# Moving a convolution's layer norm to tokens on partitions, and some work and loads ahead of it

## The edit

It changes where the norm's statistics lie, which engines compute them, and where several loads and pieces of work stand in the programs. The sums become matmuls with the data as stationary operand and a mean pattern of 4 columns, so that tokens lie on partitions; VectorE forms the variance on 128x4, GpSimd raises it to the power -0.5, VectorE widens mean and reciprocal deviation to 128x128, TensorE transposes both back (in fp32, through bank 7) and VectorE copies them. ScalarE's moments and square root are gone. The first three convolution units stand after the last three gate products. `T` is built in steps 22 to 37 of stage 1 instead of 6 to 21; its table, the query columns and the gate columns of the input weights are loaded five to ten steps later; `ropeq` gets memory of its own beside `krotT` and is loaded with block 24; `wk` and `wv` are loaded after the halo is placed. The last segment's transposes are a unit of their own ("N") in the attention's list.

```diff
-    phase_mean = cpat[:, 36:164]
+    phase_mean = cpat[:, 36:164].rearrange("p (f c) -> p f c", c=32)[:, :, 0]
...
+            if b == 24:
+                e.dma_start(ropeq[64:128, :, :]..., ropeq_d.ap()).then_inc(s_ropeq, 16)
...
         e.wait_ge(s_pcv, 17)
-        e.dma_start(ropeq[64:128, :, :]..., ropeq_d.ap()).then_inc(s_ropeq, 16)
...
+    def pool_root(e, s):
+        e.wait_ge(s_var, s + 1 if s < 3 else 5)
...
+        e.tensor_tensor(lns[:, 8:12], lns[:, 4:8], mhalf[:, 0:1].broadcast_to([128, 4]), ALU.pow).then_inc(s_lrs, 1)
...
-        e.dma_start(wtab[:], wtab_d.ap(), ...).then_inc(s_wtab, 16)
...
-            if t == 4:
+            if t == 9:
+                e.dma_start(wtab[:], wtab_d.ap(), ...).then_inc(s_wtab, 16)
+            if t == 10:
                 e.dma_start(win[:, :, 1024:1408], ...).then_inc(s_wq, 16)
-            if 6 <= t < 14:
-                e.dma_start(win[:, t - 6, 0:1024], ...).then_inc(s_wglu, 16)
+            if 11 <= t < 19:
+                e.dma_start(win[:, t - 11, 0:1024], ...).then_inc(s_wglu, 16)
...
                 mm.then_inc(s_pglu, 1)
+                if m >= 17:
+                    pe_conv_unit(e, m - 17)
...
-                mm = e.matmul(ps[:, 6, c0:c0 + 128], phase_mean, full[:, (4 * s + g // 4) % 6, g % 4, :], ...)
+                mm = e.matmul(ps[:, 6, c0:c0 + 4], full[:, (4 * s + g // 4) % 6, g % 4, :], phase_mean, ...)
...
+    def pe_turn(e, s):
+        e.wait_ge(s_wm, s + 1 if s < 3 else 5)
+        e.wait_ge(s_wr, s + 1)
+        for z in range(2):
+            mm = e.transpose(ps[:, 7, 132 * z:132 * z + 128], wide[:, z, :], identf[:])
...
+        for x in range(3, 17):
+            pe_conv_unit(e, x)
...
-        act_moments(e, 0)
         act_square_unit(e, 6)
-        act_root(e, 0)
         act_swish(e, 0)
...
                 act_swish(e, 2)
-                act_moments(e, 3)
-                act_root(e, 3)
...
-            if 6 <= t < 22:
-                e.tensor_tensor(T[:, t - 6, :, :], ...).then_inc(s_T, 1)
+            if 22 <= t < 38:
+                e.tensor_tensor(T[:, t - 22, :, :], ...).then_inc(s_T, 1)
...
+        e.tensor_copy(wide[:, 0, :]..., ps[:, 6, 0:4].unsqueeze(2).broadcast_to([128, 4, 32])).then_inc(s_wm, 1)
+        e.tensor_tensor(lns[:, 0:4], ps[:, 6, 0:4], wide[:, 0, 0:128:32], ALU.mult).then_inc(s_v1, 1)
+        e.scalar_tensor_tensor(lns[:, 4:8], ps[:, 6, 4:8], EPS, lns[:, 0:4], ALU.add, ALU.subtract).then_inc(s_var, 1)
...
+        return e.tensor_copy(mr[:, :, 0:w], ps[:, 7, 0:264]...[:, :, 0:w])
...
-        e.reciprocal(cstat[:, 2, 0:w], cstat[:, 1, 0:w]).then_inc(s_rs, 1)
-            e.tensor_tensor(y, y, cstat[:, 0, 0:w]..., ALU.subtract).then_inc(s_t1, 1)
+            e.tensor_tensor(y, y, mr[:, 0, 0:w]..., ALU.subtract).then_inc(s_t1, 1)
```

More of the change, by code:

```diff
@@ L105, in build @@
     cpat = A.up("cpat", [128, 164], BF)
+    identf = A.up("identf", [128, 128])
     chan_eye = cpat[:, 0:32]
     phase_col = cpat[:, 32:36]
-    phase_mean = cpat[:, 36:164]
+    phase_mean = cpat[:, 36:164].rearrange("p (f c) -> p f c", c=32)[:, :, 0]
     vecs = A.up("vecs", [128, NV])
@@ L126, in build @@
     ckvnT = A.up("ckvnT", [128, 2, NK], BF)
+    mark_krot = A.lo
     krotT = A.up("krotT", [32, NK], BF)
+    A.lo = mark_krot
+    ropeq = A.up("ropeq", [128, 4, SEGW])
     cqnT = A.up("cqnT", [128, 3, NOWN], BF)
@@ L160, in build @@
     xts += [A.up("xt%d" % (3 + i), [128, D]) for i in range(2)]
+    uTh = A.up("uTh", [128, 4, 128], BF)
     NX = len(xts)
@@ L181, in build @@
     ysh = A.up("ysh", [128, 16, 4], BF)
-    cstat = A.up("cstat", [128, 3, 132])
+    lns = A.up("lns", [128, 12])
+    lnh = A.up("lnh", [4, 12])
+    wide = A.up("wide", [128, 2, 128])
+    wideh = A.up("wideh", [4, 2, 128])
+    mr = A.up("mr", [128, 2, 132])
     A.lo = mark1 + 24288
@@ L304, in build @@
     STAT_AFTER = {5: 0, 9: 1, 12: 2}
+    TURN_AFTER = {7: 0, 11: 1, 14: 2}
     s_ysp = sem("conv_squared_pool")
@@ L319, in build @@
     s_pstat = sem("ln_sums")
[L320 to L324, removed]
+    s_v1 = sem("ln_mean_squared")
+    s_var = sem("ln_variance")
+    s_wm = sem("ln_mean_widened")
+    s_lrs = sem("ln_rstd")
+    s_lrh = sem("ln_halo_rstd")
+    s_wr = sem("ln_rstd_widened")
+    s_pex = sem("ln_turned")
+    s_mr = sem("ln_turned_copied")
+    s_idf = sem("ident_widened")
     s_t1 = sem("ln_centred")
@@ L382, in evictions @@
     def evictions(un):
-        return 1 if un[0] in ("V", "S") or (un[0] == "Q" and un[2] < 0) else 2 if un[0] == "K" else 3
+        return 1 if un[0] in ("V", "S", "N") or (un[0] == "Q" and un[2] < 0) else 2 if un[0] == "K" else 3
     def spread(us, extra):
@@ L435, in build @@
     for u, un in enumerate(U3):
-        if un[0] in ("K", "V", "Q", "S"):
+        if un[0] in ("K", "V", "Q", "S", "N"):
             nprod_at[u] = len(nprod_at) + 1
@@ L443, in build @@
                 kv_at3[u] = len(kv_at3) + 1
-            for key in [] if un[0] == "S" else ([(un[0], un[1], un[2])] if un[0] != "V" else [("V", un[1], bi) for bi in un[2]]):
+            for key in [] if un[0] in ("S", "N") else ([(un[0], un[1], un[2])] if un[0] != "V" else [("V", un[1], bi) for bi in un[2]]):
                 supply_of[key] = u
@@ L548, in sp_program @@
                 e.dma_start(vecs[:], vecs_d.ap()).then_inc(s_vecs, 16)
+            if b == 24:
+                e.dma_start(ropeq[64:128, :, :].rearrange("p k c -> p (k c)"), ropeq_d.ap()).then_inc(s_ropeq, 16)
             if b == 5:
@@ L629, in sp_program @@
             e.wait_ge(s_out[i], 16 * (8 + i))
+    def pool_root(e, s):
+        e.wait_ge(s_var, s + 1 if s < 3 else 5)
+        if s == 3:
+            e.tensor_tensor(lnh[:, 8:12], lnh[:, 4:8], mhalf[0:4, 0:1].broadcast_to([4, 4]), ALU.pow).then_inc(s_lrh, 1)
+            e.wait_ge(s_lrh, 1)
+        e.tensor_tensor(lns[:, 8:12], lns[:, 4:8], mhalf[:, 0:1].broadcast_to([128, 4]), ALU.pow).then_inc(s_lrs, 1)
+        e.wait_ge(s_lrs, s + 1)
     def pool_program(e):
@@ L659, in pool_program @@
             e.dma_start(wuq[:, kc, :], wuq_d.ap()[:, kc, :], max_dma_last_dim=8192).then_inc(s_w3, 16)
+        e.wait_ge(s_relh, 16 * 64)
         for kc in range(2):
@@ L665, in pool_program @@
         for x, (s, v) in enumerate(CU):
+            if x - 1 in STAT_AFTER:
+                pool_root(e, STAT_AFTER[x - 1])
             if v >= 0 and 4 * s + v >= 6:
@@ L679, in pool_program @@
         nw = 0
-        for u in sorted(list(q_at3) + [s_at[s] - 10.5 for s in s_at] + [s_at[3] + 2.5]):
+        for u in sorted(list(q_at3) + [s_at[s] - 10.5 for s in s_at] + [s_at[3] + 2.5, min(gidx) + 0.25]):
+            if u == min(gidx) + 0.25:
+                pool_root(e, 3)
+                continue
             if u == s_at[3] + 2.5:
@@ L826, in pe_stage1, with pe_conv_unit @@
                 mm.then_inc(s_ptr, 1)
+    def pe_conv_unit(e, x):
+        s, v = CU[x]
+        if x == 0:
+            e.wait_ge(s_nT, n_act(NB1))
+            e.wait_ge(s_nTb, n_dve(NB1))
+            e.wait_ge(s_relh, 16 * 64)
+        if x == 2:
+            e.wait_ge(s_latT, NU1)
+        if x == 4:
+            e.wait_ge(s_lat, NU1)
+        if v == 0:
+            e.wait_ge(s_rel[s], 16 * 16)
+        if s == 0:
+            e.wait_ge(s_T, 4 * v + 4)
+        if x >= 5:
+            e.wait_ge(s_y, x - 4)
+        if v < 0:
+            for g in range(16):
+                for m in range(1, 9):
+                    mm = e.matmul(ps[:, x % 5, g * 4:g * 4 + 4], T[:, g, 4 * m:4 * m + 4, :].rearrange("p a b -> p (a b)"), R[:, g, :, m - 1],
+                                  start=(g == 0 and m == 1), stop=(m == 8), skip_group_check=True)
+        else:
+            for gi in range(4):
+                g = 4 * v + gi
+                for m in range(9):
+                    mm = e.matmul(ps[:, x % 5, gi * 128:gi * 128 + 128], T[:, g, 4 * m:4 * m + 4, :].rearrange("p a b -> p (a b)"), R[:, g, s, m:m + 128],
+                                  start=(gi == 0 and m == 0), stop=(m == 8), skip_group_check=True)
+        mm.then_inc(s_pcv, 1)
     def pe_stats(e, s):
@@ L833, in pe_stats @@
         if s >= 1:
-            e.wait_ge(s_m2a, s)
-            e.wait_ge(s_var, 2 * s)
-        for (c0, full, halo) in ((0, ybf, ybh), (256, ysq, ysh)):
+            e.wait_ge(s_wm, s)
+            e.wait_ge(s_var, s)
+        for (c0, full, halo) in ((0, ybf, ybh), (4, ysq, ysh)):
             for g in range(16):
-                mm = e.matmul(ps[:, 6, c0:c0 + 128], phase_mean, full[:, (4 * s + g // 4) % 6, g % 4, :], start=(c0 == 0 and g == 0), stop=(g == 15), skip_group_check=True)
+                mm = e.matmul(ps[:, 6, c0:c0 + 4], full[:, (4 * s + g // 4) % 6, g % 4, :], phase_mean, start=(c0 == 0 and g == 0), stop=(g == 15), skip_group_check=True)
@@ L839, in pe_stats @@
             if s == 3:
                 for g in range(16):
-                    mm = e.matmul(ps[:, 6, c0 + 128:c0 + 132], phase_mean, halo[:, g, :], start=False, stop=(g == 15), skip_group_check=True)
```

(112 more changed lines are left out.)

28 lines of the change are left out of this document (4 added, 24 removed).

## What the kernel has to compute

```python
n = rms_norm(h, mix_norm_g)
z = n @ w_in                       # [512 value | 512 gate | 384 c_q | 256 c_kv | 32 k_r]
a, gate, c_q, c_kv, k_r = jnp.split(z, [...], axis=-1)
u = a * jax.nn.sigmoid(gate)
u = causal_depthwise_conv(u, conv_w, conv_b)                 # width 31, 512 channels
u = jax.nn.silu(layer_norm(u, conv_ln_g, conv_ln_b))         # over the 512 channels
q = rms_norm(c_q) @ w_uq; kv = rms_norm(c_kv) @ w_ukv        # 8 heads, rotary on 32 dims
o = block_causal_attention(qf, kf, v, chunk_id)
h = h + concat(rms_norm(u), rms_norm(o)) @ w_out
h = h + (silu(g) * val) @ w_ffn_down                         # gated MLP, conv of width 3
```

## Where the time went without the edit

| | before |
|---|---|
| median of two runs | 1229.68 us |
| the profiled execution's own time | 1212.71 us |
| its span on the slowest core | 1211.0 us |
| TensorE matmul busy | 1069.3 us (88%) |
| VectorE busy | 685.1 us (57%) |
| ScalarE busy | 742.1 us (61%) |
| GpSimd busy | 363.0 us (30%) |
| bytes moved | 88.52 MB |

### Profiler output for the unedited kernel

How to read it: one execution, slowest core, us unless ns; L and a number is a source line. 1 busy time by engine, 2 the same in 40 slices (tenths; PEclk the granted TensorE clock), 3 DMA queues, 4 the chain that set the end, 5 groups by cost and what they waited for, 6 DMA issues and landing times.

```text
span 1211.0 us, 26643 instructions; the slowest of 8 cores (1206.7 to 1211.0 us)
## 1 busy us (share of the span) xinstructions
PE 1069.3 (88%) x9006; PEld 589.0 (49%) x9114; DVE 685.1 (57%) x1184; ACT 742.1 (61%) x1193; POOL 363.0 (30%) x463
## 2 busy tenths in 40 slices
PE   3658999945788889889998998999999999999997
PEld 2436554943454555555554444444444444444443
DVE  3996553455255544544212997888888888823222
ACT  4666653366887789888996897555555555411111
POOL 3876432321020341423200221343333333300000
PEclk9889999976899999999998999999999999999999
DMA  9943215221111111111060772233333232223332
GB/s 238 207 128 110 69 4 86 63 53 14 14 13 14 14 10 28 54 29 37 2 141 19 221 216 77 53 53 55 63 65 54 54 53 36 70 70 105 118 118 95
DMA packets 92019, 88.52 MB, mean 73 GB/s; under 512 B 66320, under 2 KB 69392, under 8 KB 91628
## 3 DMA queue, kind: packets, MB, share of 16 engines
q1 hardware_dynamic: 81168, 64.58, 19.5%
q0 software_dynamic: 10720, 22.24, 11.6%
HBM read 86.84 MB, written 16.78 MB: 86 GB/s over the span
## 4 chain that ended last, share of the span: by engine, by line
PE 63%; SPq 13%; DVE 8%; issue 7%; DMA 3%; ACT 3%; POOL 2%; DVEq 0%; POOLq 0%; ACTq 0%
PE ps L1050 25%; PE ps L1074 12%; SPq L577 11%; PE ps L962 6%; PE ps L989 4%; PE ps L813 3%; PE ps L790 2%; PE ps L792 2%; PE ps L866 2%; SPq L582 2%; DMA win<-win 2%; DVE h L1547 1%; DMA ropeq<-ropeq 1%; ACT R L1169 1%; SPq L586 1%
## 5 line engine op out<-in xcount | busy, mean ns | idle before, releaser
L1227 ACT ACTIVATE PT<-ps 128x1024 bf16<-128x1024 f32 x320 | 296.7, 1041 | 44.7 <-PE ps L962 42.6
L1050 PE MATMUL ps<-nT,wup 128*128 128x512 bf16 x1374 | 306.2, 380 | 4.9 <-DVE acc L1570 2.9
L1050 PEld LDWEIGHTS ps<-nT,wup 128*128 128x128 bf16 x1408 | 135.2, 97 | 166.1 <-issue 5.6
L1279 ACT ACTIVATE acc<-ps,vecs 128x512 f32<-128x512 f32 x176 | 127.3, 774 | 136.4 <-PE ps L1050 136.4
L962 PE MATMUL ps<-QT,KT 96*128 96x512 bf16 (+6 forms) x672 | 189.8, 370 | 3.2 <-ACT PT L1227 0.4
L989 PEld LDWEIGHTS ps<-Vt,PT 128*128 128x128 bf16 (+1 forms) x2496 | 111.9, 98 | 106.6 <-issue 71.9
L989 PE MATMUL ps<-Vt,PT 128*128 128x65 bf16 (+1 forms) x2496 | 132.5, 195 | 30.9 <-ACT PT L1227 14.4
L1568 DVE SCALAR_TENSOR_TENSOR acc<-ps,vecs,acc 128x510 f32<-128x510 f32 x176 | 131.0, 744 | 43.1 <-ACT acc L1279 43.0
L748 POOL TENSOR_TENSOR actT<-sg,acc 128x510 bf16<-128x510 f32 x88 | 95.7, 1087 | 197.9 <-ACT sg L1286 195.9
L1074 PE MATMUL ps<-wdn,actT 128*128 128x512 bf16 x690 | 151.4, 379 | 0.7
L1570 DVE SCALAR_TENSOR_TENSOR acc<-ps,vecs,acc 128x510 f32<-128x510 f32 x176 | 131.7, 748 | 18.3
(11 more groups left out here) (178 smaller groups left out, 1445.3 us busy)
## 6 DMA issues: line engine op xcount, KB each, us to landing
xt<-xw SPq DMA_DIRECT2D x32, 512.0 KB, 3.9
wup<-wup POOLq DMA_DIRECT2D x22, 512.0 KB, 6.6
xt<-xp SPq DMA_DIRECT2D x16, 512.0 KB, 9.3
h_spill<-h SPq DMA_DIRECT2D x64, 128.0 KB, 2.4
h1r<-h_spill SPq DMA_DIRECT2D x16, 512.0 KB, 4.7
out<-outs SPq DMA_DIRECT2D x15, 512.0 KB, 3.0
wdn<-wdn POOLq DMA_DIRECT2D x22, 256.0 KB, 7.3
swT<-R SPq DMA_DIRECT2D x256, 8.0 KB, 1.8
```

The lines of the kernel that those rows point to most:

```text
L1050: mm = e.matmul(ps[:, b0 + z, :], wups[j % 4][:, kc, z * 128:(z + 1) * 128], nT2[:, kc, k, 0:SEG], start=(kc == 0), stop=(kc == 7))
L1227: e.activation(PTs[g % 3][:nk, 0:w], ps[:nk, b0:b0 + 2, :].rearrange("p b c -> p (b c)")[:, 0:w], AF.Exp, scale=SCALE).then_inc(s_exp, 1)
L1279: e.activation(accs[m % 3][z][:], ps[:, up_bank(m) + z, :], AF.Identity, bias=vecs[:, V_FB + cc:V_FB + cc + 1], scale=vecs[:, V_FW + cc * ...
```

## On the chip

Change in run time: -0.72%.

The kernel after the change takes 1209.08 us (median of 11 runs) against 1217.63 us before (median of 10, the two shown above among them). The ratio is 0.9928, with a 95% interval of 0.9909 to 0.9948: about 8.7 us faster, 0.7%, and clear of noise, but well under the 22 us of the sum. The 1229.68 us given for the kernel before were the median of the first two runs (1217.62 and 1241.73 us) and stand 12 us above that of the ten. (The comparison leaves runs at a disturbed clock out.)

What follows compares the result with a forecast made beforehand. TensorE was taken as short of work in two stretches, VectorE pacing the early one. Gains of 8 + 3 + 3 + 2 + 4 + 2 = 22 us gave 1196 from 1217.6 or 1208 from 1229.68; predicted 1205 us, range 1186 to 1224.

Steps and rivals of the forecast that it cites:

- the 22 us of the sum: Over both stretches: the predicted gains 8, 3, 3, 2, 4 and 2 us added together.
- The stretches: Early blocks between 20 and 104 us, and the convolution with the start of attention; TensorE short of work in both.
- I take 8 us: Early blocks, 20 to 104 us: tap builds and weight loads moved later save 8 of VectorE's 20 us.
- 3 us for the wait behind a square: Second segment's sums: TensorE idles 4.79 us around them, after a square following root and swish; 3 us saved.
- 3 us for the narrow sums: Sums as width-4 matmuls: 0.03 us against 0.12 us each, four times 32, less transposes back; 3 us net.
- 2 us for the first units among the gates: First convolution units among the gate products fill gaps such as the 1.69 us one; 2 us.
- The early rotary table, 4 us: Start of attention: loading the rotary table early ends VectorE's 3.92 us wait; 4 us.
- The earlier first exponentials, 2 us: Start of attention: without the last root's 1.28 us table load and the preceding moments, exponentials start sooner; 2 us.
- The stated way to lose: First gate and first queries: late gate columns stall TensorE, VectorE's widening and copying delays queries; 1236 us.

## Looking back

### Why the prediction was right in direction and too large by more than half

**The stretches were right, the sum wasn't.** The prediction added six gains, before and at the start of attention, to 22 us; 8.7 us were measured. The step that failed is "Together 8 + 3 + 3 + 2 + 4 + 2 = 22 us", which takes every microsecond saved there through to the end, and looks only at the compute engines. From the 1217.6 us of the fast end the sum gives 1196 us, 13 us too low. The 1205 us that were stated lie nearer to the measured 1209 us because they also lean on the median of the first two runs, which stood 12 us too high; that is luck. The 1209 us lie within the stated range of 1186 to 1224 us, but the range held it by its width.

**The main cause is SyncE's DMA queue.** It copies the mask rows of the first four heads, then issues 306 small copies (the placements of the swish output and its statistics), then the staging loads of the output weights, in that order, and the change moved none of it. On core 6 TensorE was 8.7 us early at the first gate product over 512 tokens, 16.5 us early at the end of the convolution, and 14.0 us early at the first score product (265.89 against 279.91 us), after 13.0 us of waiting for mask rows. It was 13.8 us early at about 420 us. Then GpSimd took its first staged weights only 4.4 us early (475.77 against 480.13 us), TensorE waited 8.2 us behind that and went on at a granted clock of 0.50 to 0.54, and its lead was 2.9 us; the core ended 1.4 us early. Letting the first head wait for its own rows alone gave 1.1 us over the changed kernel, within noise; moving the staging loads to GpSimd alone gave 3.4 us; both together gave 10.4 us, at a ratio of 0.984 to the kernel before. More than the 8.7 us that the change had brought was held by these two waits. That the two edits would give next to nothing in the kernel before is argued from its trace, where TensorE did not wait for the mask rows and waited at most 1.4 us behind the staging loads; it wasn't run. The page before could have warned: SyncE's queue already held 13% of its chain of waits.

**Stage 1, "I take 8 us" for building `T` and loading its table and the gate columns later: right in size.** The first gate product over 512 tokens came 8.7 us earlier on core 6. With builds and loads put back to their early steps, the changed kernel took 6.3 us longer, and the one without the two waits 8.1 us longer; in the first of these the convolution on core 6 ended 8.3 us later (251.62 against 243.34 us). VectorE's busy time between 20 and 104 us fell by 9.3 us, as the reason given would have it, but builds and loads were only put back together, so which of them brought the gain isn't shown.

**The convolution, 3 us for the wait behind a square, 3 us for the narrow sums, 2 us for the first units among the gates: about right together.** With the stage 1 part put back, the convolution on core 6 still ended 8.2 us earlier than before (251.62 against 259.85 us), 0.9 us of them there at the first gate product already. No run separates the three. A new wait of 2.65 us for the widened statistics is inside it. Two steps of the working don't hold. The square is said to follow root and swish. In the trace before, on core 2, it ran on GpSimd from 245.12 us, behind VectorE's bias of 243.73 us. VectorE had waited 5.68 us for ScalarE's moments, which came after the swish; the root's table load began only at 243.89 us, beside the bias. And a saving of 0.12 - 0.03 us on each of 128 matmuls is 11 us, and the transposes back, 0.25 us a pair, don't bring that to 3. The 0.12 us hold only where they were read, behind the 4.79 us wait; on core 6 the granted clock there was 0.50. At the full clock a group of 32 took 1.78 us on core 6 and now takes 0.86 us.

**The early rotary table, 4 us: right in sign, low in size.** With the table loaded late again the changed kernel took 6.1 us longer. The prediction read the price as the 3.92 us that VectorE waited for it. But in the kernel before, and in the changed one with the table late, it arrived 24.2 to 25.5 us after the mask copies in front of it had been issued, whether it was issued 0.5 or 12.6 us behind them: it is their wait as much as its own. With the convolution ending 16.5 us sooner, VectorE waited 18.86 us for it. Moving it early removes that, and uncovers the mask rows: the first score product waits for them instead.

**The earlier first exponentials, 2 us: came, and didn't last.** From the first score product to the first value product it is 4.1 us on core 6 against 6.3 us before, and the root's table load of 1.28 us between them is gone. But by the product behind the last swish the lead is 13.0 us, less than the 14.0 us at the first score product (295.74 against 308.75 us).

**The stated way to lose** (gate columns too late for the first gate, and slow widening on VectorE) didn't happen: TensorE has no wait for them at the gate products. Its one wait for input weights up to 110 us stands at an earlier projection, 3.5 us on core 6 against 3.1 us before.

One statement of the Trainium skill, page "DMA: Bandwidth & Descriptors", bears on this. Its section "Queues, rings and completion order" says that SyncE has one ring on each of the DMA engines and that descriptors there are consumed in ring order. The trace agrees: the late rotary table arrived 24.2 to 25.5 us behind the last mask copy's issue on all cores, in the kernel before and in the changed one with the late table.

### What to carry to other kernels

Before adding up gains, list what each DMA queue still has to issue in order, and when it will reach the transfers that the next stage needs: a queue of hundreds of small copies is an engine with a critical path of its own, though no busy share shows it; the chain of waits does. Where the cores' spans drift apart after a change, and each removed wait gives back less than its length, look for two waits in series on one queue, and test them together as well as one by one. A load that the next stage needs belongs ahead of the bulk copies or on another queue, and a wait on a group of loads should be split so that the first consumer waits for its own.

### What the runs showed of the hardware

In eight cores of two kernels the load of 514 KB arrived 24.2 to 25.5 us after the last of twelve copies of 68 to 257 KB ahead of it on the same queue had been issued, whether it was issued 0.5 or 12.6 us behind them. In the changed kernel and in the one with the stage 1 part put back, the twelve themselves were all there 21.3 us after that issue, on every core; with the staging loads moved to GpSimd it was 22.9 to 23.7 us. In 13 us of that time the 16 DMA engines were busy 0.12 on average.

SyncE's issue of one small copy took about 0.6 us (the median of 256 copies of 8 KB), and some issues of the mask rows took 3 to 4.5 us each, as that of the fourth head's query mask (4.45 us): the issuing engine itself was held up, which delays everything behind it. With both waits removed, the 256 copies occupied SyncE for 188.42 us, 0.74 us each.

After TensorE had stood idle for 8.24 us, the granted clock was 0.50 to 0.54 from 480 to 490 us, against 1.00 in the same stretch before, and the core's lead fell by 10.9 us in all.

That core 6 is worse off than core 4 in the changed kernel goes with how fast the queue advanced on each: SyncE reached the mask rows at 226.68 us on core 6 and at 219.47 us on core 4, and the placements of the halo at 438.34 and 425.24 us. What made the queues differ wasn't tried.
